# A diffusion/flow backbone step with expert retrieval: the gelu of the prompt tile's dots moved behind query column 9 on ScalarE

**Profiler page.** The page is one execution under the profiler, slowest core; times in us unless marked ns, Lnnn a source line. Parts: engine busy times, 40 slices in busy tenths (PEclk is TensorE's granted clock), DMA queues, the critical chain, the costliest instruction groups (busy, mean ns, idle before and its releaser), DMA issues.

```text
span 3646.9 us, 38497 instructions
## 1 busy us (share of the span) xinstructions
PE 3437.4 (94%) x12606; PEld 2118.2 (58%) x12606; DVE 2616.3 (72%) x6009; ACT 857.9 (24%) x2206; POOL 1678.0 (46%) x1362
## 2 busy tenths in 40 slices
PE   6898989999889999999988989899997999999998
PEld 2455456889778444444435554578896964444443
DVE  0378787898976866666645788689988767656666
ACT  1114311147732000000021161111675310000000
POOL 2035465444632555566400643654456226556661
PEclk9898999999999999999989979999998999999999
DMA  9967588999999999999965865899999999999994
GB/s 346 338 214 277 191 316 313 373 377 365 408 391 379 396 414 414 393 415 413 364 246 172 333 201 200 299 399 375 376 379 408 377 372 406 413 413 397 411 415 169
DMA packets 413990, 1263.50 MB, mean 346 GB/s; under 512 B 36240, under 2 KB 139664, under 8 KB 370784
## 3 DMA queue, kind: packets, MB, share of 16 engines
q0 software_dynamic: 192000, 721.61, 51.0%
q1 hardware_dynamic: 171808, 514.20, 37.0%
q10 hardware_dynamic: 49984, 25.23, 2.3%
HBM read 1174.07 MB, written 86.84 MB: 346 GB/s over the span
## 4 chain that ended last, share of the span: by engine, by line
PE 68%; DVE 12%; DMA 10%; POOL 4%; issue 3%; ACT 2%; SPq 1%; ACTq 0%; DVEq 0%; POOLq 0%
PE P L999 24%; PE P L971 12%; PE V L999 6%; PE O L999 6%; POOL ring L686 4%; PE P L772 4%; PE T L983 3%; DVE late L1360 3%; PE P L945 3%; DMA gate_d<-hT 3%; PE P L755 2%; DMA ring<-in_w_mod_dram 2%; PE O L819 2%; DVE ring L1342 2%; DMA acts_d<-late 1%
## 5 line engine op out<-in xcount | busy, mean ns | idle before, releaser
L686 POOL DMA_INDIRECT ring<-in_peer_u_dram,eidx x768 | 977.4, 1273 | 1018.0 <-DVE ring L1342 657.7
L1342 DVE SCALAR_TENSOR_TENSOR ring<-ring,h 128x1024 f32<-128x1024 f32 x768 | 917.0, 1221 | 149.9 <-DMA ring<-in_peer_u_dram,eidx 144.4
L686 POOL DMA_INDIRECT ring<-in_peer_v_dram,eidx x512 | 660.8, 1291 | 650.5 <-DVE late L1360 391.1
L999 PE MATMUL P<-w_ring,area 128*128 128x512 f32 x2048 | 920.0, 592 | 1.5 <-issue 1.5
L971 PE MATMUL P<-hT,w_ring 128*128 128x256 f32 x4096 | 919.9, 383 | 0.0
L971 PEld LDWEIGHTS P<-hT,w_ring 128*128 128x128 f32 x4096 | 777.4, 193 | 102.0
L999 PEld LDWEIGHTS P<-w_ring,area 128*128 128x128 f32 x2048 | 388.9, 190 | 491.7 <-issue 491.7
L1360 DVE SCALAR_TENSOR_TENSOR late<-ring,dots,late 128x1024 f32<-128x1024 f32 x254 | 325.5, 1282 | 41.7 <-DMA ring<-in_peer_v_dram,eidx 27.4
L1360 DVE SCALAR_TENSOR_TENSOR h<-ring,dots,h 128x1024 f32<-128x1024 f32 x254 | 325.6, 1282 | 22.3 <-DMA ring<-in_peer_v_dram,eidx 6.8
L999 PE MATMUL V<-w_ring,qT 128*128 128x512 f32 x512 | 261.5, 592 | 0.0
L999 PE MATMUL O<-w_ring,qT 128*128 128x512 f32 x512 | 261.4, 592 | 0.0
(11 more groups left out here) (235 smaller groups left out, 3349.5 us busy)
## 6 DMA issues: line engine op xcount, KB each, us to landing
w_ring<-in_peer_uT_dram SPq DMA_DIRECT2D x128, 1024.0 KB, 8.6
w_ring<-in_peer_vB_dram SPq DMA_DIRECT2D x128, 1024.0 KB, 8.0
ring<-in_w_mod_dram POOLq DMA_DIRECT2D x48, 1024.0 KB, 8.3
w_ring<-in_peer_wq_dram SPq DMA_DIRECT2D x64, 512.0 KB, 7.2
h<-acts_d SPq DMA_DIRECT2D x64, 512.0 KB, 10.0
w_ring<-in_w_in_dram SPq DMA_DIRECT2D x48, 512.0 KB, 5.1
area<-gate_d SPq DMA_DIRECT2D x16, 1536.0 KB, 14.5
hT<-gate_d SPq DMA_DIRECT2D x16, 1536.0 KB, 14.9
```

What stands on the lines that cost most here:

```text
L686: pool.indirect_dma_start(out=ring[:, b, :], out_offset=None, in_=tables["uv".index(phase)], in_offset=bass.IndirectOffsetOnAxis(ap=eidx[: ...
L999: mm = pe.matmul(bank[ACC[2 * t + half]][:, :], w, uv_ring[:, b // 2 % (WR // 2), b % 2, half * 512:(half + 1) * 512], start=b == 0, stop= ...
L1342: dve.scalar_tensor_tensor(ring[:, b, :], ring[:, b, :], 1.0, h2[:, k, :], ALU.mult, ALU.mult, accum_out=dots[:, k, row:row + 1]).then_inc ...
```

**Old kernel.**

| | us |
|---|---|
| time, median of 3 runs | 3650.7 (3638.9 to 3652.12) |
| profiled execution, span | 3646.9 |
| PE busy | 3437.4 (94%) |
| DVE busy | 2616.3 (72%) |
| ACT busy | 857.9 (24%) |
| PE idle ahead of the keys' matmul of column 7, layer 0 / 1 | 8.74 / 8.57 |
| DVE idle ahead of key columns 6 and 7, layer 0 / 1 | 18.59 / 18.70 |
| PE wait ahead of the slots' transpose of block 43, layer 0 / 1 | 4.9 / 2.2 |
| load of ScalarE's table for the gelu, first gelu of each layer | 1.28 |

**Reference program.**

```python
def peer(h, w_q, key1, key2, u_tab, v_tab):
    q = (x @ w_q).reshape(n, PEER_HEADS, 2, PEER_HALF)
    s1 = jnp.einsum('nhd,kd->nhk', q[:, :, 0], key1)
    s2 = jnp.einsum('nhd,kd->nhk', q[:, :, 1], key2)
    t1, i1 = lax.top_k(s1, PEER_TOPK)
    t2, i2 = lax.top_k(s2, PEER_TOPK)
    cand = (t1[..., :, None] + t2[..., None, :]).reshape(n, PEER_HEADS, PEER_TOPK * PEER_TOPK)
    top, pos = lax.top_k(cand, PEER_TOPK)
    idx = jnp.take_along_axis(cand_idx, pos, axis=-1)
    g = jax.nn.softmax(top, axis=-1)
    def experts(args):
        a = jnp.einsum('thkd,td->thk', u_tab[ib], xb)
        w = (jax.nn.gelu(a) * gb)
        return jnp.einsum('thk,thkd->td', w, v_tab[ib])
```

**Patch.** On ScalarE the gelu of the prompt's dots now follows query column 9 and key column 8; it stood ahead of query column 7 and key column 6. On VectorE the pair of key columns 6 and 7 is now searched ahead of the weights (which wait for the gelu) and the first five v rows; in each later step j, too, the pair is searched ahead of the v rows of its step.

```diff
--- before.py
+++ after.py
@@ -61,6 +61,7 @@
 IN_ROWS = 36
 OUT_ROWS = 2
 QUERY_ROWS = 52
+PROMPT_GELU = 9
 PV_LATE = 100
 V_DONE = KEYS - 1
 
@@ -1138,8 +1139,6 @@
                                            ready(job)[:, :].rearrange("p (c n) -> p c n", c=4), ACT.Copy
                                            ).then_inc(emptied[BANK[job]], 1)
                     for j in range(2 * PH + 1):
-                        if g == "S" and j == 7:
-                            gelu_dots(0)
                         if j < 2 * PH:
 
                             job = ("query", g, j)
@@ -1157,6 +1156,8 @@
                                            ACT.Copy).then_inc(emptied[BANK[job]], 1)
                             if j == 4:
                                 modulation("turned")
+                        if g == "S" and j == PROMPT_GELU:
+                            gelu_dots(0)
 
                 def scaled_hots(k, q):
 
@@ -1717,11 +1718,11 @@
                     for j in range(2 * PH):
                         if latent and j < 5:
                             prompt_rows(4)
+                        first_tile_keys(g, j)
                         if latent and j == 7:
                             expert_weights(0)
                         if latent and j >= 7:
                             add_rows(0, QUERY_ROWS * (j - 7) // 9, QUERY_ROWS * (j - 6) // 9)
-                        first_tile_keys(g, j)
                     for step in range(6):
                         choose(tiles[0], step)
```

**Effect.** The edit hardly moved the run time (+0.45%).

| | before | after |
|---|---|---|
| time, median of 5 runs, us | 3643.97 (3638.9 to 3652.12) | 3661.23 (3657.71 to 3666.24) |
| ratio to before, 95% interval | 1 | 1.0045 [1.003, 1.006] |
| profiled execution, span, us | 3646.9 | 3659.4 |

What follows compares the result with a forecast made beforehand. VectorE's finish of tile 3's search was taken to bound the kernel, not TensorE. Row 5's delay, gathers and clock summed to some 5 to 6 us per layer, 11 on about 3648: 3659 us, 8 in 10 between 3643 and 3674.

Steps and rivals of the forecast that it cites:

- time saved ahead of block 43 becomes a longer wait there: TensorE, dense u stage: it stops at block 43 for VectorE's tile 3 search, 4.9 us in layer 0, 2.2 in layer 1.
- The next query group comes 9.4 us earlier: TensorE behind query column 7: without its stall of 8.74 us the next query group starts about 9.4 us earlier.
- key columns 6 and 7 are searched from 564 us: VectorE: key columns 6 and 7 arrive at about 564 us instead of 573.34 and are searched by 566.4.
- VectorE stands at v row 5 two us later: VectorE, layer 0: weights and first five v rows follow the later gelu, so row 5 at about 577.9 against 575.81.
- The steps of the sum: ScalarE: key column 8 at 568.7, copies 0.8, table load 1.28, gelu ends near 571.1; then VectorE's 6.7 us.
- The gather ring no longer runs five rows ahead: Gathers of v rows in VectorE's idle time: the ring loses its five-row lead, 1 to 5 us per layer.
- A slower clock behind the longer wait: TensorE at block 43: a slower clock behind its longer wait, about 1 us on the per-layer sum.
- The other side: Strongest opposing case: gathers keep up, VectorE reaches tile 3's slots no later, TensorE keeps most of 9.4 us; about 3632 us.

**Why the prediction was right, and where it was not.**

**The outcome.** The prediction gave 3659 us, some 11 us slower, within 0.5%. Measured were 3661.2 us against 3644.0, ratio 1.0045 [1.003, 1.006]. The direction was right and the rise was given too small, 11 us against 17 in the medians and 12.5 between the profiled executions. That the time came within 2.2 us is in part luck: the base of 3648 us was 4 us above the measured one, and two terms of the sum were wrong in opposite directions (VectorE's start at v row 5, given 2 us too late, and the waits for gathered rows, given too small).

**The main cause.** In each layer TensorE stops at block 43 of the dense u stage for the slots of tile 3, so VectorE, which has them ready last, decides when it goes on. The change brings VectorE there later: 6.0 us in layer 0 and 4.3 us in layer 1, counted from the copy of query column 4. The change ended TensorE's stall of 8.74 us, and TensorE began the dense stage 10.0 us earlier, while VectorE stood at v row 5 no earlier (47.0 us after that copy, 47.2 before), because the gelu, and with it the first v rows, had been moved from 544.86 to 567.59. The loads and stores of the dense stage then ran beside more of the gathers: from 600 to 660 us a gather took 16.3 us from issue to landing instead of 13.2, and VectorE's waits for gathered rows grew from 11.5 to 18.2 us in layer 0 and from 8.6 to 13.7 in layer 1. That the early start of the dense stage costs these waits is shown by one wait added to the changed kernel, which began that stage 10 us later: VectorE stood at v row 5 as in the changed kernel, its only waits from there to the slots were again for gathered rows, these fell to 7.6 and 8.2 us, it was at the slots 9.2 and 4.7 us earlier, and the kernel took 3639.8 us. That it works through the DMA traffic is argued from the landing times; no run changed the traffic alone.

**"TensorE is 94% busy but does not set the pace; time saved ahead of block 43 becomes a longer wait there."** Right. The wait grew from 4.9 to 20.9 us in layer 0 and from 2.2 to 16.6 in layer 1. In layer 0 the growth of 16.0 us is the 10.0 by which TensorE started earlier and the 6.0 by which VectorE came later.

**"The next query group comes 9.4 us earlier, key columns 6 and 7 are searched from 564 us."** The group came as predicted, the search of its first columns earlier. Query column 8 was copied 11.6 us earlier, counted from query column 4 (31.9 us behind it, 43.5 before). The group began 9.7 us earlier on that count; what was left out is that its first column came 22.5 us behind its start instead of 24.5. In the kernel before, TensorE's granted clock was 0.50 of full speed from 545.8, when the stall ended, to 551.6; in the changed kernel it was 1.00 behind the same column. The search began at 560.9.

**"VectorE stands at v row 5 two us later."** Wrong by those 2 us: it stood there at the same time within 0.2 us, as the copy that the gelu follows came those 2 us sooner. The steps of the sum themselves hold: the key column followed its query column's copy by 6.0 us, and the table load of 1.28 us was no longer hidden. The Trainium skill, page ScalarE: Activation LUTs, section What ACT_TABLE_LOAD costs, gives 1283 ns for the load, and this trace agrees with 1.28 us. The same section adds a drain of about 1380 ns to a switch; here the load began at 566.30 and the gelu at 567.59, so in this place no such time shows.

**"The gather ring no longer runs five rows ahead, 1 to 5 us per layer."** The cost was there and larger, 6.7 us of added waits in layer 0 and 5.1 in layer 1, but the reason was wrong. With the dense stage held back the ring stood still just as long, and the waits were 7.6 us, less than the 11.5 of before. What the runs point to is how far VectorE is when the dense stage begins. With the gelu directly behind query column 7 and VectorE in its old order, row 5 and the dense stage both came 11.6 us earlier, and the waits stayed at 11.0 us. It is no exact rule. From row 5 to the start of the dense stage in layer 0, and then the waits of both layers together, it was 37.5 us and 20.1 us before, 37.9 and 15.8 with the dense stage held back, 27.7 and 31.9 in the changed kernel, and 29.9 and 22.9 with the gelu directly behind query column 7 and VectorE's new order. The prediction moved the dense stage forward and did not ask what its loads would do to the gathers. The Trainium skill, page DMA: Bandwidth & Descriptors, section Queues, rings and completion order, says that each DMA engine takes turns between the queues that have work for it, packet by packet. The trace agrees so far as it can show it: when the queue of the dense stage's loads and stores moved 1.7 MB more in 60 us, that of the gathers moved 1.6 MB less.

**"A slower clock behind the longer wait, about 1 us per layer."** Right in sum, not in each layer. From the transposes of block 43 to the next transposes, with 64 matmuls between them, TensorE took 15.68 us in layer 0 and 14.17 in layer 1 before, and 16.12 and 16.61 in the changed kernel, with the granted clock at 0.50 of full speed for the first 4 us; with the dense stage held back and no wait there it was 14.17 in both, at 1.00. So the slower clock cost 0.4 us more in layer 0, where the wait of 4.9 us had already cost 1.5 before, and 2.4 us more in layer 1. These 2.8 us are nearly all of the 3.1 us that the profiled changed kernel lost behind the slots of the two layers.

**The other side: "the gathers keep up and TensorE keeps most of its 9.4 us, 3632 us."** It did not come, but it was near at hand. With the gelu directly behind query column 7, where the stall also ends, and VectorE's order left alone, the kernel took 3626.1 us. From there the measured slowdown comes in two steps: VectorE's new order alone takes it to 3646.7 (+20.6 us), and the gelu's place behind query column 9 to 3661.2 (+14.5 us), against a gain of 20.2 us from ending the stall (3646.3 us for the kernel before in the same comparison).

**What stays open.** Holding the dense stage back gained 21 us in the medians and 17.8 between the profiled executions. VectorE's earlier arrival at the slots of both layers makes 13.9 of them and TensorE's full clock behind block 43 another 4.4. Why the waits for gathered rows fell below those of before, with the dense stage starting where it did before, stays open. With the gelu directly behind query column 7, in either order, the stretch from layer 0's slots to layer 1's query column 4 took 1555 us instead of the 1550.4 of before, so part of the gain was given back there; the cause is not known.

**What to carry to other kernels.**

Before a stall of a busy engine is taken away, look for the next place where that engine waits, and ask which engine ends that wait: if the change does not bring that other engine forward as well, the saved time comes back as a longer wait. Ask too what starts earlier with the freed engine: here its dense stage started beside more of the gathers of the engine that sets the pace, and starting the same work 10 us later made the changed kernel 21 us faster. A blocking instruction on an in-order engine belongs where that engine has nothing else to do, which here was one column on (behind the column that TensorE needed), and not three.

**What the runs showed of the hardware.**

- Where the DMA engines are full (a busy share of 1.01 to 1.02 from 600 to 660 us), the landing time of a gather mostly rises with the other queue's traffic. Over the seven kernels it was 9.3 us with 7.34 MB of it in 60 us, 13.2 with 8.27, 14.3 with 8.63, 15.0 with 9.81, 16.2 with 9.93 and 16.3 with 9.96; the fastest kernel, further on with its rows by then, is the exception with 14.5 us at 10.54 MB (24 gathers, 30 to 33 in the others).
- A row that is used earlier, before the other stream begins, can be worth more than its own time: between the two places of the gelu with VectorE's new order, 3.8 us at row 5 were 10.2 us at the slots in layer 0 and 6.0 in layer 1.
- After a stall of 8.74 us the eight matmuls of a key column took 2.05 us instead of 1.13, and the query group behind them 29.56 us instead of 27.63, with the granted clock at 0.50 of full speed (the lower of its two levels, 1.2 GHz) from 545.8 to 551.6 us. That is 2.9 us beyond the stall itself, and 3.0 in layer 1 (stall of 8.57 us). With VectorE's half of the change alone the stalls of 8.50 and 7.74 us cost only 1.4 and 1.7 us beyond themselves, so a stall of one size does not have one price.
- The price behind block 43 did not grow with the wait ahead of it. The 64 matmuls behind it took 13.98 us at the full clock (1.00, 2.4 GHz) with the dense stage held back, where TensorE had not waited. They took 15.06 us after the longest wait of all runs (22.3 us) and 15.18 us after one of 4.9 us, and at most 16.35 us (after 14.7 us).
